# Retention's norm at other attention items, and modulation weights in pieces of 1024 columns

**Profile.** The page is one execution under the profiler, slowest core; times in us unless marked ns, Lnnn a source line. Parts: engine busy times, 40 slices in busy tenths (PEclk is TensorE's granted clock), DMA queues, the critical chain, the costliest instruction groups (busy, mean ns, idle before and its releaser), DMA issues. The chain is left out here.

```text
span 1135.4 us, 10792 instructions
## 1 busy us (share of the span) xinstructions
PE 944.7 (83%) x4074; PEld 460.1 (41%) x4074; DVE 363.1 (32%) x740; ACT 217.2 (19%) x464; POOL 109.2 (10%) x198
## 2 busy tenths in 40 slices
PE   3799998877889897699988959998877964888773
PEld 0455555454443354233333326665433441333231
DVE  1510178246642235111111126038245241211012
ACT  0210212336430110001101113022443010010001
POOL 1100000004400002100000021011004002000001
PEclk9899999778999996799989979998969965899997
DMA  8922579000752646768989672235009475579993
GB/s 308 370 75 74 181 304 394 23 1 1 260 204 97 219 152 266 286 229 307 364 296 414 259 275 97 103 134 201 1 7 361 170 277 223 198 281 340 413 381 130
DMA packets 84706, 246.21 MB, mean 217 GB/s; under 512 B 6768, under 2 KB 17648, under 8 KB 80288
## 3 DMA queue, kind: packets, MB, share of 16 engines
q1 hardware_dynamic: 72688, 203.21, 48.5%
q0 software_dynamic: 8064, 29.36, 6.9%
q10 hardware_dynamic: 3888, 12.72, 2.8%
HBM read 213.30 MB, written 31.98 MB: 216 GB/s over the span
## 5 line engine op out<-in xcount | busy, mean ns | idle before, releaser
L744 PE MATMUL ps<-wring,hT_buf 128*128 128x384 f32 (+3 forms) x576 | 176.8, 467 | 0.0
L1102 PE MATMUL ps<-wring,hT_buf 128*64 128x512 f32 x352 | 162.5, 624 | 3.6 <-DMA mla_buf<-in_moe_w_up 3.1
L744 PEld LDWEIGHTS ps<-wring,hT_buf 128*128 128x128 f32 x576 | 107.2, 192 | 68.0 <-issue 5.8
L1102 PE MATMUL ps<-dec_buf,hT_buf 128*64 128x512 f32 x192 | 95.1, 643 | 7.0 <-DMA wring<-in_moe_w_up 3.9
L2058 DVE COPY hT_buf<-ps 128x512 f32<-128x512 f32 x48 | 33.2, 691 | 152.1 <-PE ps L1078 149.6
L1102 PE MATMUL ps<-mla_buf,hT_buf 128*64 128x512 f32 x176 | 81.1, 599 | 0.4 <-issue 0.4
L684 PE MATMUL ps<-wring,c_pad 128*32 128x512 f32 x384 | 53.7, 685 | 25.2 <-DMA wring<-in_ada_w 25.2
L1078 PE MATMUL ps<-ident,tokens 128*128 128x128 f32 x192 | 36.9, 319 | 38.8 <-DMA tokens<-slots 17.6
L1798 DVE SCALAR_TENSOR_TENSOR work<-work,conv_vec 128x512 f32<-128x512 f32 (+1 forms) x120 | 63.8, 610 | 0.0
L1022 PE MATMUL ps<-wring,hT_buf 128*128 128x512 f32 x144 | 63.8, 592 | 0.0
L1102 PEld LDWEIGHTS ps<-wring,hT_buf 128*64 128x64 f32 x352 | 44.7, 142 | 44.2 <-issue 41.2
(11 more groups left out here) (229 smaller groups left out, 1167.1 us busy)
## 6 DMA issues: line engine op xcount, KB each, us to landing
wring<-in_ada_w SPq DMA_DIRECT2D x24, 2048.0 KB, 9.0
tokens<-slots POOLq DMA_DIRECT2D x32, 512.0 KB, 5.2
wring<-in_moe_w_down SPq DMA_DIRECT2D x15, 1024.0 KB, 13.9
wring<-in_moe_w_gate SPq DMA_DIRECT2D x28, 512.0 KB, 8.5
wring<-in_moe_w_up SPq DMA_DIRECT2D x28, 512.0 KB, 9.6
tail_buf<-in_moe_w_down SPq DMA_DIRECT2D x14, 1024.0 KB, 14.4
wring<-in_w_in SPq DMA_DIRECT2D x8, 1536.0 KB, 12.5
slots<-work ACTq DMA_DIRECT2D x24, 512.0 KB, 7.2
```

The source lines that it names most:

```text
L744: last = T.matmul(ps[:, 4 + j % 2, cols], hT[:, k, tok(t)], w[:, k, cols], start=(k == 0), stop=(k == KD - 1))
L1102: last = T.matmul(ps[half, i % 2, :].rearrange("p (u n) -> p u n", u=2), slot_hT[:, v, kk, half], gu_of(l, pair, e)[:, :, kk, :], start=(k ...
```

**Old kernel.**

- time, median of three runs: 1131.81 us (1130.88 to 1142.58)
- profiled execution: its own time, its span: 1137.27 us, 1135.4 us
- granted TensorE clock, mean: 0.906
- TensorE matmul busy: 944.7 us, 83%
- VectorE, ScalarE, GpSimd busy: 363.1 us, 217.2 us, 109.2 us
- modulation matmuls (line 684): 53.7 us busy, 25.2 us idle before them, released by the weights' DMA
- modulation weights: 24 transfers of 2048 KB, median 9.0 us from issue to landing
- moved by DMA: 246.21 MB, mean 217 GB/s

**Computes.**

```python
for l in range(DEPTH):
    mod_l = (silu_c @ ada_w[l] + ada_b[l])[:, None, :]      # ada_w[l]: 1024 x 6144
    mod_c = (silu_cc @ ada_w[l] + ada_b[l])[None, None, :]
    sh1, sc1, g1, sh2, sc2, g2 = jnp.split(mod_l, 6, axis=-1)
    ...
    h_l = modulate(rmsnorm(x, norm1_w[l]), sh1, sc1)
    o_c, o_l = mixing_sublayer(...)   # conv | retention | latent attention, one output projection
    x = x + g1 * o_l
    h_l = modulate(rmsnorm(x, norm2_w[l]), sh2, sc2)
    x = x + g2 * grouped_moe(h_l, ...)

def head_groupnorm(y):
    yf = y.astype(jnp.float32)
    mu = jnp.mean(yf, axis=-1, keepdims=True)
    var = jnp.mean(jnp.square(yf - mu), axis=-1, keepdims=True)
    return (yf - mu) * lax.rsqrt(var + RET_GN_EPS)
```

**Change tried.** The modulation units are cut the other way: a unit has half the rows and 1024 columns, so that two units are accumulated in two PSUM banks and both halves of a vector are ready after the second. There are three bias buffers instead of two. ScalarE's squares come one item after VectorE's centring; in the layer with two passes the centring and what follows is one item later, while the copy out of PSUM stays at item 4.

```diff
-        ada_bias = sb("ada_bias", [P, 2, 512])
+        ada_bias = sb("ada_bias", [P, 3, 512])
...
-        NORM_AT = [[(1, 0, 3), (4, 1, 0), (5, 1, 1), (7, 1, 2), (10, 1, 3)],
+        NORM_IN_AT = 4
+        NORM_AT = [[(1, 0, 3), (5, 1, 0), (6, 1, 1), (8, 1, 2), (11, 1, 3)],
                    [(1, 0, 0), (2, 0, 1), (4, 0, 2), (5, 0, 3)]]
...
-                    src = dram["ada_w"][l].rearrange("(p k) n -> p k n", k=KD)[:, :, col:col + 512]
+                    src = dram["ada_w"][l].rearrange("(p k) n -> p k n", k=KD)[:, 4 * half:4 * half + 4, col0:col0 + D]
                     b = ada_at(l, a, j)
-                    if b >= 2:
-                        sp.wait_ge(s_ada_rows, b - 1)
+                    if b >= 3:
+                        sp.wait_ge(s_ada_rows, b - 2)
...
-                if a and u < 4:
-                    pe.wait_ge(s_ada_rows, n)
-                elif n >= 2:
-                    pe.wait_ge(s_ada_rows, n - 1)
-                for step in range(2):
+                ks = u % 2
+                if n - ks > 0:
+                    pe.wait_ge(s_ada_rows, n - ks)
+                for half in range(2):
                     for strip in range(4):
-                        k = 2 * strip + step
-                        last = T.matmul(ps[32 * strip:32 * strip + 32, 6 if a and u < 4 else n % 2, :], c_pad[:, k, :], w[:, k, :],
-                                        start=(step == 0), stop=(step == 1),
+                        last = T.matmul(ps[32 * strip:32 * strip + 32, (6 if a and u < 4 else 0) + half, :], c_pad[:, 4 * ks + strip, :],
+                                        w[:, strip, half * 512:(half + 1) * 512], start=(ks == 0), stop=(ks == 1),
                                         tile_position=(0, 32 * strip))
...
-                    if (i, 1, 0) in NORM_AT[l]:
+                    if i == NORM_IN_AT and RET_PASSES[l] == 2:
                         groupnorm_in(l, 1)
                     for tile in range(2):
-                        if (i, RET_PASSES[l] - 1, tile) in NORM_AT[l]:
+                        if (i - 1, RET_PASSES[l] - 1, tile) in NORM_AT[l]:
                             groupnorm_sq(l, RET_PASSES[l] - 1, [tile])
...
-            def rows(l, a, u):
+            def rows(l, a, second):
-                n = ada_at(l, a, u)
-                dve.wait_ge(s_ada_part, n + 1)
-                dve.wait_ge(s_bias[n % 2], 16 * (n // 2 + 1))
-                V.tensor_tensor(mod_rows(l, a, u), ps[:, 6 if a and u < 4 else n % 2, :], ada_bias[:, n % 2, :],
-                                ALU.add).then_inc(s_ada_rows, 1)
+                if second % 2 == 0:
+                    return
+                for u in (second - 1, second):
+                    n = ada_at(l, a, u)
+                    dve.wait_ge(s_ada_part, ada_at(l, a, second) + 1)
+                    dve.wait_ge(s_bias[n % 3], 16 * (n // 3 + 1))
+                    V.tensor_tensor(mod_rows(l, a, u), ps[:, (6 if a and u < 4 else 0) + n % 2, :], ada_bias[:, n % 3, :],
+                                    ALU.add).then_inc(s_ada_rows, 1)
```

More of the change, by code:

```diff
@@ L273, in build @@
         s_wslot = [sem(f"s_wslot{j}") for j in range(N_WSLOT)]
-        s_bias = [sem(f"s_bias{j}") for j in range(2)]
+        s_bias = [sem(f"s_bias{j}") for j in range(3)]
         s_normw = sem("s_normw")
@@ L482, in load_unit @@
                     q, half = MOD_UNITS[j]
-                    col = (a * 3 + (1, 0, 2)[q]) * D + half * 512
-                    src = dram["ada_w"][l].rearrange("(p k) n -> p k n", k=KD)[:, :, col:col + 512]
+                    col0 = (a * 3 + (1, 0, 2)[q]) * D
+                    col = col0 + half * 512
+                    src = dram["ada_w"][l].rearrange("(p k) n -> p k n", k=KD)[:, 4 * half:4 * half + 4, col0:col0 + D]
                     b = ada_at(l, a, j)
-                    if b >= 2:
-                        sp.wait_ge(s_ada_rows, b - 1)
+                    if b >= 3:
+                        sp.wait_ge(s_ada_rows, b - 2)
                     elif b == 0:
                         sp.wait_ge(s_bias_zero, 1)
-                    sp.dma_start(ada_bias[0:2, b % 2, :],
-                                 dram["ada_b"][l:l + 1, col:col + 512].to_broadcast([2, 512])).then_inc(s_bias[b % 2], 16)
+                    sp.dma_start(ada_bias[0:2, b % 3, :],
+                                 dram["ada_b"][l:l + 1, col:col + 512].to_broadcast([2, 512])).then_inc(s_bias[b % 3], 16)
                 elif u[0] == "in":
@@ L496, in load_unit @@
                     src = dram["w_out"][l].rearrange("(k p) n -> p k n", p=P)[:, :, u[2] * 512:u[2] * 512 + 512]
-                sp.dma_start(unit_view(n), src).then_inc(s_wslot[slot], 16)
+                dst = wring[:, slot, :].rearrange("p (k n) -> p k n", k=4) if u[0] == "ada" else unit_view(n)
+                sp.dma_start(dst, src).then_inc(s_wslot[slot], 16)
             def load_norm_w(l, a):
@@ L675, in modulate @@
                 w_wait(pe, unit_at[("ada", l, a, u)])
-                w = unit_view(unit_at[("ada", l, a, u)])
-                if a and u < 4:
-                    pe.wait_ge(s_ada_rows, n)
-                elif n >= 2:
-                    pe.wait_ge(s_ada_rows, n - 1)
-                for step in range(2):
+                w = wring[:, slot_at[unit_at[("ada", l, a, u)]][0], :].rearrange("p (k n) -> p k n", k=4)
+                ks = u % 2
+                if n - ks > 0:
+                    pe.wait_ge(s_ada_rows, n - ks)
+                for half in range(2):
                     for strip in range(4):
-                        k = 2 * strip + step
-                        last = T.matmul(ps[32 * strip:32 * strip + 32, 6 if a and u < 4 else n % 2, :], c_pad[:, k, :], w[:, k, :],
-                                        start=(step == 0), stop=(step == 1),
+                        last = T.matmul(ps[32 * strip:32 * strip + 32, (6 if a and u < 4 else 0) + half, :], c_pad[:, 4 * ks + strip, :],
+                                        w[:, strip, half * 512:(half + 1) * 512], start=(ks == 0), stop=(ks == 1),
                                         tile_position=(0, 32 * strip))
```

**After the run.** The kernel needs nearly the same time, 0.48% less.

The changed kernel takes 1131.80 us (median of 20 runs, 1122.62 to 1140.31). The kernel before, run beside it, takes 1137.33 us (20 runs, 1130.88 to 1143.26). The ratio is 0.9952, with a 95% interval of 0.9931 to 0.9974: a gain of about 5.5 us, not the 12 us that were forecast. The profiled execution took 1130.19 us, with a span of 1128.3 us.

What follows compares the result with a forecast made beforehand. It held the start bound by modulation weights and x arriving, the output projection by weight slots, attention by ScalarE waiting for VectorE. Savings of 4, 3, 3 and 4 us made 14, less 2: 1120 us, between 1107 and 1131.

Steps and rivals of the forecast that it cites:

- three places: The start, the first layer's output projection and attention in both layers, forecast to save 14 us together before a deduction of 2.
- ScalarE's waits in attention: ScalarE waits for VectorE's centring before the squares; gone one item later, saving 3 us in the first layer, 4 in the second.
- the fourth modulation unit land 5 us earlier: At the start, a third bias buffer and larger pieces bring the fourth weight unit about 5 us earlier than 31.43.
- Start: Modulation weights at the kernel's start: third bias buffer, larger pieces and paired bias additions save 4 us.
- The 10% for larger pieces: Modulation weight transfers at the start: larger pieces should move the same bytes some 10% faster.
- The paired additions: At the start, adding the bias in pairs gives back one addition, 0.7 us.
- Output projection: First layer's output projection: TensorE waits four times for weight units reusing one slot; faster landing saves 3 us in all.
- Attention: Squares one item later end ScalarE's waits for VectorE's centring: 3 us in the first layer, 4 in the second.
- The other half of the second layer's term: Second layer's attention: VectorE meets TensorE twice instead of four times, counted within that layer's 4 us.
- Loss behind it: Expert stages: some of the gain is lost where experts then wait for weights, 2 us taken off.

**Why the prediction was wrong.**

The prediction named three places and the right direction, and its sum was more than twice too large: 12 us forecast, 5.5 measured (ratio 0.9952, 0.9931 to 0.9974), 5.0 ± 1.1 at equal granted clock. These steps failed: it took ScalarE's waits in attention for lost time, 7 us, it had the fourth modulation unit land 5 us earlier, and it gave faster landing 3 us in the output projection. The main cause of what was measured is the norm part: with the squares one item behind the centring, the later centring in the first layer, and nothing else of the change, the kernel took 4.1 ± 1.3 us less at equal clock (ratio 0.9959, 0.9927 to 0.9991). The rest is the third bias buffer, 2.0 ± 1.4 us by itself at equal clock, though its plain ratio is not clear of 1 (0.9990, 0.9956 to 1.0025).

Point by point:

- Start, forecast 4 us from a third bias buffer and larger pieces: 2.1 measured, the first tile scaled at 35.94 us and not 38.07. The step that failed is that the fourth unit would land 5 us earlier: it was used 3.0 us earlier, at 28.41 and not 31.43. Most of that is the buffer: with the third buffer alone, in 2 KB pieces, it was used at 29.32. What was low in the kernel before, 328 GB/s from 16 to 28 us, was a queue that ran dry because the third unit waited for a bias buffer, and not the size of the pieces; the buffer alone gave 386. The 10% for larger pieces held from 8 to 14 us (411 to 419 GB/s against 374 to 382) and not later (366 to 397 from 16 to 28 us against 386 and 387), and with the pairing brought the fourth unit only 0.9 us forward. The paired additions, priced at 0.7 us, cost 0.6 for the second addition and some 0.3 of TensorE's wait for it, so that the first tile was scaled at 35.94 us with larger pieces and at 35.96 without.
- Output projection, forecast 3 us from faster landing: the four waits for weights went from 6.6 to 6.0 us. Kernels with the weights in 2 KB pieces had 5.9 to 6.6 us there, those in 4 KB pieces 5.7 to 6.2, so little of it, if anything, is the pieces'. Each unit is issued only when the slot is free. From issue to use the first three took 8.2, 7.8 and 8.3 us and not 9.0, 8.4 and 8.4, but the fourth 9.4 and not 8.6; why that one rose is open.
- Attention, forecast 3 us in the first layer and 4 in the second, by the waits of ScalarE taken as lost time and expected to be gone: they went from 10.4 to 6.0 us, and their sum was not the price. With the squares two items later all four were gone and the kernel was no faster than with one item (-3.1 ± 1.3 against -4.1 ± 1.3 us). The price was the round trip from VectorE's centring over square and exponential to its division, for which TensorE waited. In the second layer VectorE's 1.58 us of idle time there went, TensorE waited 2.04 us and not 3.70, and its next matmuls ran at a granted clock of 0.66 and not 0.53: 2.8 us in all (from the first maximum to the first bias addition 13.3 us and not 16.2). In the first layer no profile shows a gain. The other half of the second layer's term, VectorE meeting TensorE twice instead of four times, shortened that attention in a profile without the norm part (45.2 us and not 48.2) but added nothing to it (45.4 with both, 44.2 to 45.1 with the norm part alone) and nothing to the time: norm part and third buffer without the pairing took 5.4 ± 1.3 us less at equal clock, as much as the whole change.
- Loss behind it, forecast 2 us because experts would wait for weights: the second layer's expert stage did give back 2.2 us in the profile (165.2 us and not 163.0, from its first up projection to the combination), but the size agrees by luck, since TensorE was not left idle for more (30.7 us and not 34.1); its clock was lower. Busy times of that stage, with the granted clock third from the end, of the kernel before and then of the changed kernel:

```profile
955.00:1118.00 163.00, 128.93 (x573) 47.92 (x574) 20.37 (x38) 16.64 (x25) 9.40 (x16) 0.94 0.77 292
```

```profile
945.00:1110.00 165.00, 134.31 (x572) 49.56 (x573) 20.39 (x38) 16.64 (x25) 9.27 (x16) 0.90 0.76 288
```

  Nearly the same matmuls are busy for 134.3 us and not 128.9, at a clock of 0.90 and not 0.94. In six further kernels, each with a part of the change or a variant of it, this stage took 164.2 to 168.8 us, in the only profile of the kernel before 163.0. Whether an earlier start of the stage brings the lower clock or the one profile of before was lucky is open.

The baseline was the second weakness: the median of three runs with a spread of 12 us had been taken as a level, 5.5 us below what 20 runs gave.

**What to carry to other kernels.**

A wait is worth what the engine that sets the pace loses by it. Follow it round to that engine before adding it up: here ScalarE showed 10.4 us of waiting ahead of its squares, TensorE, which waited for VectorE's division behind them, lost about 2.8 us by it in one layer, and the last 5.6 us could be moved to another place of ScalarE without any gain. Where transfers look slow, see first whether the queue ever runs dry: here one more bias buffer of 512 columns took a stretch from 328 to 386 GB/s, and doubling the pieces as well took it only to 397. And when differences are of half a per cent, take enough runs and set each one's time against its granted clock.

**What the runs showed of the hardware.**

The same program differs by 18 us from run to run (1122.62 to 1140.31), and most of it goes with the mean granted clock (correlation -0.92), 7.4 us for each 0.01 over all kernels here. The start is part of that: the change with only the scaling in attention moved executes the same work up to the first scaled tile as the change itself, and had that tile at 39.36 us against 35.94, with a granted clock of 0.62 from 28 to 36 us where the changed kernel had 1.00. A single trace of a stage therefore does not settle 2 us here. In the second layer's attention TensorE's granted clock was 0.53 in the 6.2 us behind an idle time of 3.70 us, nearly all of it at the lower of its two levels (1.2 and 2.4 GHz), and 0.66 in the 5.1 us behind one of 2.04 us, with the same matmuls. And with the queue full, from 8 to 14 us, 4 KB pieces moved 411 to 419 GB/s and 2 KB pieces 374 to 382; from 16 to 28 us, with a third bias buffer, it was 366 to 397 against 386 and 387.
